# A query projection and the rounding of its next weights move across a stage boundary

**Profile.** One profiled execution on the slowest core, in us unless ns is written; L12 is line 12 of the kernel. 1 busy time (PEld: TensorE's weight loads), 2 busy tenths in 40 slices (PEclk: granted clock), 3 DMA queues, 4 the chain that ended last, 5 costly groups with the idle time before them and its releaser, 6 DMA issues.

```text
span 485.6 us, 5949 instructions; the slowest of 8 cores (476.4 to 485.6 us)
## 1 busy us (share of the span) xinstructions
PE 424.9 (87%) x2112; PEld 295.2 (61%) x2112; DVE 356.2 (73%) x565; ACT 240.2 (49%) x420; POOL 149.3 (31%) x158
## 2 busy tenths in 40 slices
PE   0999999897999999889683998989998997499994
PEld 0878677676888878668531465555476665344441
DVE  2825999799557788876838669698575899989552
ACT  3657845669455444221225532634521589587221
POOL 0004117222434332377779910064000023300000
PEclk9999999998999999999978999899957999699999
DMA  7998647376586412040194035044032223900051
GB/s 177 310 329 225 193 138 276 93 254 194 199 272 227 148 45 87 0 173 2 47 117 99 6 55 192 21 64 122 0 131 34 45 54 109 364 4 1 1 191 69
DMA packets 29605, 61.54 MB, mean 127 GB/s; under 512 B 14744, under 2 KB 16568, under 8 KB 28152
## 3 DMA queue, kind: packets, MB, share of 16 engines
q1 hardware_dynamic: 29576, 61.16, 42.9%
HBM read 55.12 MB, written 4.59 MB: 123 GB/s over the span
## 4 chain that ended last, share of the span: by engine, by line
PE 18%; DVE 16%; issue 6%; ACT 5%; DMA 4%; SPq 1%; DVEq 0%; POOLq 0%; POOL 0%; ACTq 0%
PE own_d_ps L1365 4%; PE own_acc L1236 3%; DVE all_weights L253 3%; DVE own_mixed L1627 2%; PE own_j_ps L1365 2%; DMA lines<-past_gate_attn 2%; PE own_acc L1355 2%; ACT all_weights L245 2%; DMA all_weights<-in_w 2%; PE own_y_ps L1255 2%; PE own_j_ps L1289 1%; SPq L1154 1%; ACT all_weights L201 1%; DVE all_gain_scaled L230 1%; DVE own_mixed L1687 1%
## 5 line engine op out<-in xcount | busy, mean ns | idle before, releaser
L878 PE MATMUL past_acc<-past_w_hi,past_x_hi 128*128 128x512 f32 x256 | 105.3, 411 | 12.2 <-DVE past_w_lo L735 11.7
L878 PE MATMUL past_acc<-past_w_lo,past_x_hi 128*128 128x512 f32 x256 | 100.7, 393 | 0.0
L878 PE MATMUL past_acc<-past_w_hi,past_x_lo 128*128 128x512 f32 x256 | 100.6, 393 | 0.0
L1236 PE MATMUL own_acc<-all_weights 128*128 128x512 f16 x312 | 74.6, 398 | 5.3 <-PEq L265 5.3
L539 DVE TENSOR_TENSOR past_x_lo<-all_weights,past_x_hi 128x1024 fp32r<-128x1024 f32 x32 | 41.3, 1292 | 44.5 <-ACT past_x_hi L412 44.3
L878 PEld LDWEIGHTS past_acc<-past_w_hi,past_x_hi 128*128 128x128 f32 x256 | 48.8, 191 | 22.6 <-issue 12.5
L412 ACT CAST past_x_hi<-all_weights 128x1024 fp32r<-128x1024 f32 x32 | 33.4, 1044 | 52.5 <-PE past_acc L878 29.5
L1236 PEld LDWEIGHTS own_acc<-all_weights 128*128 128x128 f16 x312 | 31.4, 103 | 44.2 <-issue 13.0
L878 PEld LDWEIGHTS past_acc<-past_w_hi,past_x_lo 128*128 128x128 f32 x256 | 48.6, 190 | 10.6
L878 PEld LDWEIGHTS past_acc<-past_w_lo,past_x_hi 128*128 128x128 f32 x256 | 48.7, 190 | 9.5
L245 ACT ACTIVATE all_weights<-all_weights,all_gain_scaled 128x256 f16<-128x256 f32 x56 | 25.9, 501 | 46.6 <-DVE all_top L233 25.4
(11 more groups left out here) (320 smaller groups left out, 748.2 us busy)
## 6 DMA issues: line engine op xcount, KB each, us to landing
all_weights<-in_x_t SPq DMA_DIRECT2D x32, 512.0 KB, 6.1
all_weights<-in_x_tok SPq DMA_DIRECT2D x32, 512.0 KB, 5.2
all_weights<-in_w SPq DMA_DIRECT2D x7, 1024.0 KB, 6.9
all_weights<-in_w_out SPq DMA_DIRECT2D x1, 2560.0 KB, 11.1
past_u<-in_w SPq DMA_DIRECT2D x4, 512.0 KB, 10.1
own_cos<-in_x_tok SPq DMA_DIRECT2D x4, 512.0 KB, 8.5
out<-own_sin SPq DMA_DIRECT2D x8, 256.0 KB, 2.0
all_weights<-in_w_out SPq DMA_DIRECT2D x1, 1536.0 KB, 6.9
```

Source lines behind the costliest of these rows:

```text
L878: last = nc.tensor.matmul(acc[:, t % 3, :], x[:, t % 3, k, :], w[:, k, :], start=m == 0, stop=m == len(steps) - 1)
L1236: last = nc.tensor.matmul(out, w[:, k, c0:c0 + P], x[:, k, :], start=m == 0, stop=m == last_step)
```

**Old kernel.**

| | before |
|---|---|
| time, median of 3 runs (lowest, highest) | 485.24 us (482.98, 485.84) |
| the profiled execution: time, span of its slowest core | 487.37 us, 485.6 us |
| spans of the 8 cores | 476.4 to 485.6 us |
| granted TensorE clock, by core | 0.949 to 0.973 |
| TensorE busy (slowest core) | 424.9 us, 87% |
| VectorE busy | 356.2 us, 73% |
| ScalarE busy | 240.2 us, 49% |
| GpSimd busy | 149.3 us, 31% |

**Task.**

```python
z = rmsnorm(x, norm_g) @ w_in            # w_in: 1024 x 2304
u, g_ssm, q, k, v, g_attn = split(z)
y_ssm  = s5(u, ...) * silu(g_ssm)         # 32 groups, complex diagonal state of 64, whole sequence
y_attn = swa(q, k, v, ...) * silu(g_attn) # 8 query heads, 2 kv heads, own and previous chunk of 64
out = rmsnorm(x + concat([y_ssm, y_attn]) @ w_out, final_norm_g)
```

**Change tried.** Projection 0 (piece 1) is issued by TensorE at the end of its list of the past block, so its function, its accumulator `acc` and its semaphore become members of the layer. Piece 2 is squared, scaled and rounded within the past block, with VectorE's rows after the late pairs 9, 11 and 13; piece 3 is squared there too. In the own block the load of piece 4 goes ahead of the loads of `u_own`, the load of piece 5 ahead of the wait for `lines`, and the rounding of piece 4 between the first and second pass of `output_powers`.

```diff
+            self.acc = self.ps(ctx, "acc", [P, 2, 512])
             self.past()
...
+    def project(self, pe, n, between=None):
+        p, kind, c = USES[n]
+        _, w_hi, w_lo = self.piece(p)
+        pe.wait_ge(self.w_lo_done, KT * (p + 1))
+        out = self.acc[:, n % 2, :]
+        own = ((self.own_hi, w_hi), (self.own_hi, w_lo), (self.own_lo, w_hi))
...
+            for m, (k, x, w) in enumerate((k, x, w) for k in range(KT) for x, w in own):
+                last = nc.tensor.matmul(out, w[:, k, c0:c0 + P], x[:, k, :], start=m == 0, stop=m == last_step)
+        last.then_inc(self.proj_done, 1)
...
 past block, ScalarE, loop over the tiles
                     if t > TILES:
                         stage_u(t - TILES - 1)
+                    if t == TILES + 1:
+                        self.square_piece(act, 2)
+                        self.piece_hi(act, 2, range(0, 3))
+                    if t == TILES + 2:
+                        self.piece_hi(act, 2, range(3, 6))
+                        self.square_piece(act, 3)
+                    if t == TILES + 3:
+                        self.piece_hi(act, 2, range(6, KT))
...
 past block, VectorE
                 for n in range(2, ND):
                     late(n)
+                    if n == 9:
+                        self.scale_piece(v, 2, t_ps[:, 0:1])
+                    for k in {9: range(0, 2), 11: range(2, 5), 13: range(5, KT)}.get(n, ()):
+                        self.piece_lo_row(v, 2, k)
...
 past block, TensorE
+                def middle(o):
+                    late_pairs(o, 0)
+                    if o == 2:
+                        pe.wait_ge(self.piece_scale, 1)
+                        self.spread_energy(pe, 2, t_ps[:, 0:1])
                 for o in range(4):
-                    tile(TILES + o, lambda: late_pairs(o, 0))
+                    tile(TILES + o, lambda: middle(o))
...
                 turn_u(PAIRS - 1)
+                pe.wait_ge(own_hi_ready, PAIRS + 1)
+                pe.wait_ge(own_lo_ready, PAIRS + 1)
+                self.project(pe, 0)
...
 own block, SyncE
+                sp.wait_ge(proj_done, last_use(1) + 1)
+                self.load_piece(sp, 4)
                 sp.wait_ge(self.u_stored, 16 * 4)
                 (the eight loads of u_own)
-                for p in (4, 5):
-                    sp.wait_ge(proj_done, last_use(p - 3) + 1)
-                    self.load_piece(sp, p)
-                    if p == 4:
-                        (wait for line_ready, write lines, wait for lines, eight loads of bias)
+                sp.wait_ge(line_ready, 1)
+                (write lines)
+                sp.wait_ge(proj_done, last_use(2) + 1)
+                self.load_piece(sp, 5)
+                (wait for lines, eight loads of bias)
...
 own block, TensorE
-                project(0)
-                self.spread_energy(pe, 2, top_ps)
+                self.spread_energy(pe, 3, top_ps)
                 project(1)
                 (line matmul)
-                self.spread_energy(pe, 3, top_ps)
                 project(2)
...
 own block, ScalarE
-                self.square_piece(act, 2)
-                self.piece_hi(act, 2)
                 move(0)
-                self.square_piece(act, 3)
+                self.piece_hi(act, 3, range(0, 4))
                 move(1)
-                self.piece_hi(act, 3)
+                self.piece_hi(act, 3, range(4, KT))
...
 own block, VectorE
-                prepare(2)
                 prepare(3)
                 (line copied)
-                prepare(4)
-                output_powers()
+                output_powers(lambda: prepare(4))
                 v.wait_ge(ca_ready, 1)
                 prepare(5)
```

More of the change, by code:

```diff
@@ L68 @@
 SLOT_OF = [0, 2, 0, 1, 2, 0, 1, 2]
+USES = [(1, "q", 0), (1, "q", 1), (2, "q", 2), (2, "q", 3), (3, "k", 0), (3, "v", 0), (3, "halo", 0)]
+USES += [(4 + n // 2, "gs", n) for n in range(4)] + [(6 + n // 2, "ga", n) for n in range(4)]
 IDENT, TOP, BOT, NBOT, TURN, ONES, TAU, MINUS_HALF, KS, MS, CONSTS = (
@@ L154, in build @@
                 self.sem(ctx, "piece_squared", "gain_ready", "piece_all", "piece_scale", "w_hi_done", "w_lo_done")
-            self.piece_power = self.sem(ctx, "piece_power")
+            self.piece_power, self.proj_done = self.sem(ctx, "piece_power", "proj_done")
             self.stored = [self.sem(ctx, f"stored{n}") for n in range(2)]
@@ L254, in piece_lo_row @@
                                             in1=hi[:, k, :], op0=MUL, op1=SUB).then_inc(self.w_lo_done, 1)
+    def project(self, pe, n, between=None):
+        nc = self.nc
+        p, kind, c = USES[n]
[3 more added lines that the diff above has]
+        own = ((self.own_hi, w_hi), (self.own_hi, w_lo), (self.own_lo, w_hi))
+        before = ((self.halo_part(0), w_hi), (self.halo_part(0), w_lo), (self.halo_part(1), w_hi))
+        last_step = 3 * KT - 1
+        if kind == "v":
+            for t in range(PAIRS):
+                for m, (k, x, w) in enumerate((k, x, w) for k in range(KT) for x, w in own):
+                    last = nc.tensor.matmul(out[:, t * P:(t + 1) * P], x[:, k, t * P:(t + 1) * P], w[:, k, P:2 * P],
+                                            start=m == 0, stop=m == last_step)
+        elif kind == "halo":
+            for m, (k, x, w) in enumerate((k, x, w) for k in range(KT) for x, w in before):
+                nc.tensor.matmul(out[:, 0:CHUNK], w[:, k, 0:P], x[:, k, :], start=m == 0, stop=m == last_step)
+            for m, (k, x, w) in enumerate((k, x, w) for k in range(KT) for x, w in before):
+                last = nc.tensor.matmul(out[0:CHUNK, CHUNK:CHUNK + P], x[:, k, :], w[:, k, P:2 * P], start=m == 0,
+                                        stop=m == last_step)
+        else:
+            c0 = c % 2 * P
+            for m, (k, x, w) in enumerate((k, x, w) for k in range(KT) for x, w in own):
+                if between is not None and m == 3 * KT // 2:
+                    between()
+                last = nc.tensor.matmul(out, w[:, k, c0:c0 + P], x[:, k, :], start=m == 0, stop=m == last_step)
+        last.then_inc(self.proj_done, 1)
     def piece_lo(self, v, p):
@@ L310, in past @@
             tv = u[:, 14, :].rearrange("p (g h) -> p g h", h=GROUP)
-            acc = self.ps(ctx, "acc", [P, 3, 512])
+            third_acc = self.ps(ctx, "third_acc", [P, 512])
+            acc = [self.acc[:, 0, :], self.acc[:, 1, :], third_acc[:, :]]
             r_ps = self.ps(ctx, "r_ps", [P, OWN])
@@ L430, in move_u @@
                         act.wait_ge(rstd_ready, t // 2 + 1)
-                        nc.scalar.activation(u[:, t, :], acc[:, t % 3, :], ACT.Copy, scale=rstd[:, t:t + 1]).then_inc(u_moved, 1)
+                        nc.scalar.activation(u[:, t, :], acc[t % 3], ACT.Copy, scale=rstd[:, t:t + 1]).then_inc(u_moved, 1)
                     else:
-                        nc.scalar.activation(u_rows[:, t - TILES, :], acc[:, t % 3, :], ACT.Copy, scale=1.0 / X_SCALE).then_inc(
+                        nc.scalar.activation(u_rows[:, t - TILES, :], acc[t % 3], ACT.Copy, scale=1.0 / X_SCALE).then_inc(
                             u_moved, 1)
@@ L877, in tile @@
                             between()
-                        last = nc.tensor.matmul(acc[:, t % 3, :], x[:, t % 3, k, :], w[:, k, :], start=m == 0,
+                        last = nc.tensor.matmul(acc[t % 3], x[:, t % 3, k, :], w[:, k, :], start=m == 0,
                                                 stop=m == len(steps) - 1)
@@ L1042, in own_tokens @@
             hot, line = self.gate_attn[0:BUCKETS, 3, 0:LINE], self.gate_attn[0:HEADS, 3, LINE:2 * LINE]
-            acc = self.ps(ctx, "acc", [P, 2, 512])
+            acc = self.acc
             d_ps = self.ps(ctx, "d_ps", [P, 2, 512])
@@ L1047, in own_tokens @@
             y_ps = self.ps(ctx, "y_ps", [P, 2, 512])
-            proj_done, moved, dve, pool = self.sem(ctx, "proj_done", "moved", "dve", "pool")
+            proj_done = self.proj_done
+            moved, dve, pool = self.sem(ctx, "moved", "dve", "pool")
             small_loaded, line_done, line_ready, lines_out = self.sem(ctx, "small_loaded", "line_done", "line_ready", "lines_out")
@@ L1119, in own_tokens @@
             stored = self.stored
-            uses = [(1, "q", 0), (1, "q", 1), (2, "q", 2), (2, "q", 3), (3, "k", 0), (3, "v", 0), (3, "halo", 0)]
-            uses += [(4 + n // 2, "gs", n) for n in range(4)] + [(6 + n // 2, "ga", n) for n in range(4)]
+            uses = USES
             last_use = lambda p: max(n for n, u in enumerate(uses) if u[0] == p)
@@ L1139, in _ @@
                                  self.u_t[:, j, :].rearrange("(g h) k -> h g k", h=GROUP)).then_inc(self.u_loaded, 16)
-                for p in (4, 5):
-                    sp.wait_ge(proj_done, last_use(p - 3) + 1)
-                    self.load_piece(sp, p)
-                    if p == 4:
[L1144 to L1154, removed]
+                sp.wait_ge(line_ready, 1)
```

(17 more changed lines are left out.)

**Predicted.** TensorE was taken to set the pace, standing still three times; gains of 5.3, 7.4, 1.8 and 2.0 us (together 16.5) less 5.5 us charged gave net 11 us, from 485.24 us to 474 us, range 469 to 480.

**Outcome.** Faster: a run takes 1.2% less time than it did.

| | before | after |
|---|---|---|
| time, median (8 executions each) | 482.94 us | 479.31 us |
| ratio of the undisturbed executions (95% interval) | | 0.988 (0.985 to 0.992) |
| the profiled execution: time, span of its slowest core | 487.37 us, 485.6 us | 479.18 us, 477.4 us |
| median of the 8 core spans | 478.1 us | 475.8 us |
| VectorE busy (slowest core) | 356.2 us, 73% | 364.3 us, 76% |

The kernel became faster by about 1%, where 2.3% had been forecast: the ratio says 1.2%, the two medians in the table, 3.6 us apart, say 0.75%, and a second comparison gave 0.991 (0.987 to 0.995), with medians again 3.6 us apart. So whether the gain is over 1% stays open. The time before is 482.94 us over all eight executions; the first three, which the forecast started from, had a median of 485.24 us.

What follows compares the result with a forecast made beforehand.

Steps and rivals of the forecast that it cites:

- The first pause is filled, 5.3 us: End of the past: projection 0 fills TensorE's 5.28 us pause while VectorE and GpSimd sum states; gain 5.3 us.
- Projection 0 at full clock, 2.0 us: Projection after the first pause: following straight on busy work, it runs at 5.3 us instead of 7.30 us; gain 2.0 us.
- The pause of 7.4 us goes: Before piece 3 is scaled: TensorE's 7.41 us wait for VectorE's rounding of piece 2 is removed; gain 7.4 us.
- 1.8 us at piece 5: Before piece 5's squares: TensorE's 1.80 us pause is removed by starting the loads of pieces 4 and 5 sooner.
- The past closes 5 to 6 us later, TensorE feels 5.5 us of it: Late past: VectorE's added scaling and rows delay its end; TensorE has late pairs and a short pause; 5.5 us charged.
- The tap products, and all behind them, move up by 11 us: From the tap products, starting at 309.28 us, onward: everything moves up by the net gain of 11 us.

Runs made afterwards that it cites:

- a second comparison: The kernel after the change, unaltered, run again beside the kernel before on chip B: 480.2 us against 483.8 us, ratio 0.991 (0.987 to 0.995).

**Why only a part of the forecast gain came.**

The main cause of the outcome: the change won 7.3 us of TensorE's pauses by the state products, and 4.4 us of them were lost again behind the first tap product, because VectorE's work that was moved up came to lie beside GpSimd's drive products, and the two hold each other up. With GpSimd's drive products left out, the kernel after the change runs 8.7 us faster on its median core (466.5 against 475.2 us), while leaving the same products out of the kernel before changes nothing that can be seen (ratio 1.000, 0.989 to 1.011).

Point by point:

- "The first pause is filled, 5.3 us": it was filled in part. Projection 0 did run there, in 5.34 us, but a pause of 3.16 us stayed, since the past ended later. With projection 0 alone put back behind the past, the median core was 2 to 3 us slower. The mechanism was right, the size about half.
- "Projection 0 at full clock, 2.0 us": true of projection 0, but a low clock came to projection 1, which stood behind the remaining pause of 3.16 us: 7.0 to 8.2 us on seven of eight cores in one execution, 7.0 to 8.0 us on four of eight in another, 5.34 us on the rest. Where the pause was only 0.3 us, with the rows of piece 2 put back behind the past, projection 1 took 5.34 us on all cores. So the 2.0 us were won on a minority of the cores only (five of sixteen).
- "The pause of 7.4 us goes": right, projections 1 to 3 follow each other.
- "1.8 us at piece 5": that pause was 1.80 us on core 0, but 0 to 1.9 us on the eight cores, so it was oversized; it went, and a wait of 0.8 to 2.1 us for the output powers stood in its place on seven of eight cores (0.7 to 2.2 us on four of eight in the second execution).
- "The past closes 5 to 6 us later, TensorE feels 5.5 us of it": the past closed 7.5 us later from median to median. TensorE came to the end of its late pairs 4.3 us later (median cores, 237.0 and 241.3 us) and then paused 3.2 us: 7.5 us, where 5.5 us had been charged. Right in kind and too small. The sixteen row operations of piece 2 (eight on ScalarE, eight on VectorE) put back behind the past brought the past's end back by 6.7 us and the time down by 3.5 us: there they cost more than they saved.
- "The tap products, and all behind them, move up by 11 us": this step failed, and it made the larger part of the miss. The tap products started 7.1 us earlier, and the stage behind them only 2.7 us. The forecast priced GpSimd beside the rows in the past block and left it out in the own block. There GpSimd's work starts with the block, 7.5 us later than before, while VectorE's rows of piece 4 and its second and third pass start 6.5 to 7 us earlier (median cores). Rows and two passes took 23.7 us on core 3 (21.3 to 23.7 us on the eight) instead of the 13.9 us that they take without the drive products, and TensorE waited 4.6 us or more in the middle of the tap products for VectorE. VectorE also rounds piece 5 before it moves the first tap product; what that order alone adds was not measured.

The direction was right, and the measured 479.31 us lay inside the range of 469 to 480 us by 0.7 us. That it lay inside is luck: the forecast started from 485.24 us, 2.3 us above the median of all executions before, and the same net gain of 11 us from 482.94 us would have given about 472 us, with a range that ends near 478 us. The gain itself was a third to a half of the 11 us.

**What to carry to other kernels.**

Work that is moved up in time must be laid against what the other engines do at its new place, GpSimd above all: here the old durations of VectorE's rows and passes held only where GpSimd made no products beside them. A pause before a barrier is worth only what is left when the engine that the barrier waits for is loaded too: here the projection in TensorE's pause paid (2 to 3 us on the median core), and the rows on VectorE, which closed the block, did not (the time fell by 3.5 us without them). And when two moves are made together, run each alone: this change without its rows of piece 2 in the past block was faster (0.984, 0.979 to 0.989) than the whole (0.991, 0.987 to 0.995).

**What the runs showed of the hardware.**

- A VectorE pass with two SBUF inputs and a GpSimd product did not share, they took turns: 4.96 us and 3.67 us alone, 8.31 us for the pass when they met (sum 8.63 us), and 8.16 us beside the same product with the drive products left out. In both cases the pass ended 4.81 us after GpSimd's product did. GpSimd waited as well: a product of 128 x 512, 1.06 us alone, took 5.66 us beside the first pass. The Trainium skill, in "SBUF — State Buffer", section "SBUF: two separate sides", says that the two engines hold their common port pair as an exclusive lock for a whole instruction; the trace agrees, by the 4.81 us and the sum of 8.63 us against 8.31 us.
- GpSimd's fill of 128 x 4096 (3.50 us) held up neither the rows of piece 4 (0.89 us a pair beside it, with the rows of piece 2 put back) nor the second pass, which took 4.95 us on core 0 after the change, where the fill lay beside 2.8 us of it. A VectorE operation with one input did wait for a fill: 128 x 4 values took 2.93 us beside one of 3.08 us (with the drive products left out), and 0.93 us in the kernel after the change. The same section of the Trainium skill counts a VectorE operation with two SBUF inputs as blocked only by a GpSimd operation that reads SBUF; the 4.95 us agree for the pass.
- VectorE's products from PSUM in the late past took 1.14 to 1.16 us a pair, beside GpSimd's sums too.
- TensorE's granted clock (core 3) was 0.88 of full in the stretch of 250 to 264 us after the change, behind a pause of 3.16 us. With the rows put back it was 1.00 behind the pause of 0.32 us (242 to 248 us) and 0.76 behind the pause of 5.46 us (253 to 267 us). A pause of 3.16 us did not always bring the low clock: projection 1 behind it ran in 5.34 us on one of eight cores in one execution and on four of eight in another.
